# Moving four small routing constants to the end of on-chip memory in a hybrid decoder layer

## The chip, the cores and the metric

The kernel runs on one core of a Trainium2 chip. The metric is the time of one execution on the device in microseconds (us). Three runs of the kernel before gave 445.84 us in the median, from 444.77 to 447.06 us.

The core has a matrix engine (PE, whose weight loads the profile lists apart as PEld), a vector engine (DVE), an activation engine (ACT), a general engine (POOL) and a queue engine (SP) that issues nearly all DMA transfers. On-chip memory has 128 partitions; a buffer takes the same byte addresses in every partition, and all addresses here are bytes within a partition.

## The reference

Input is one sequence of 256 tokens with 1024 channels, float32. The layer is, cut to its core:

```
h = x + token_mixer(rms_norm(x))
    z = u @ w_in                    # 1024 -> 6144, split in six
    y_a = (rg_lru(conv4(u_rnn)) * gelu(u_gelu)) @ w_rnn_out
    y_b = silu(layer_norm(conv31(c_val * sigmoid(c_gate)))) @ w_conf_out
    mixer = (sigmoid(z_ga) * y_a + sigmoid(z_gb) * y_b) @ w_out
h = h + hierarchical_moe(rms_norm(h))
    # softmax over 4 groups, best group; softmax over its 8 experts, best two
    # 32 experts: (silu(t @ w_gate) * (t @ w_up)) @ w_down, hidden width 256
out = rms_norm(h)
```

## The kernel before

**The mixer.** Weights come in 36 panels of 1 MB (128 partitions, 8 chunks of 256 columns). A panel lands in one of four slots of the buffer `ring`. ACT writes a rounded copy (`weight_hi`, line 754) into another slot, and POOL (line 701), or now and then DVE (line 1026), replaces the panel by the difference. PE then makes three products for each of 8 chunks (lines 1519 to 1521): high weight by high operand, high weight by low operand, low weight by high operand. The weight, 128 columns, is loaded into PE; the operand, 256 columns, streams through. One chunk of output is thus 24 matmuls, and a panel has two: the first loads its weights from byte 0 of each 1024-byte piece of a slot, the second from byte 512. Operands are the mixer buffers `u_hi`, `u_lo`, `bufA`, `bufG`, `cpad`, `bufC` and `gateA`. Meanwhile DVE runs the 31-tap convolution, one tap at a time: line 1120 reads `cpad` at an offset that grows by 4 bytes a tap, adds into PSUM, and does so for eight chunks whose starts lie 1144 bytes apart.

**The routing.** After the mixer the kernel computes group and expert choices on DVE, with constants such as `desc` (descending numbers); PE ranks tokens with `tri_b` (a triangle of ones) and `ones_b` (ones), both bf16, in five matmuls (lines 1672 to 1676). `ident_b` spreads ranks over partitions (line 1803).

**The experts.** The expert weights are 96 pieces of 1 MB that go round 22 places: 12 in `ring`, 6 in `ring_high`, 2 in `extra`, and one each in `ring_gain` and `ring_out`. PE gathers tokens (line 1728), multiplies them by gate and up (line 1767: the token block `xslot` is loaded as weight, the expert's weight streams through, two or four experts at once in strips of the array), then down (line 1827), and scatters (line 1700). Before the experts, line 1630 sums squares on PE with eight matmuls that stream a single column of ones. SP issues the loads in order; each waits until its place has been read.

**What sets the order.** Every engine's instructions are written out by hand in the program, with semaphores between engines. There is no scheduler. Addresses are given out in the order in which buffers are declared, each size rounded up to 32 bytes. The mixer buffers and most expert buffers share one region, since the mixer is over when the experts need it; that region follows the small constants.

Summed in that order, `ring` starts at 16512, `extra` (shared with `hres` and `actT`) at 114816, then come the constants, and the shared region starts at 136000. The buffers of the region (`u_hi`, `u_lo`, `bufA` to `bufG`, `cpad`, `gateA`, `gateB`, `ring_high`, `ring_gain`, `hn`, `ring_out`, `xslot`, `y_hi`, `y_lo`, `sel`) begin whole multiples of 1024 bytes from its start. `ring` and `extra` start at remainder 128 when divided by 1024, the region at remainder 832.

Of the kernel before, what the change touches and what calls it, by code (L numbers as in the profile page):

```python
# [21 lines left out]
BF16 = mybir.dt.bfloat16  # L22
# [6 lines left out]
P = 128  # L29
# [10 lines left out]
NE = 32  # L40
# [123 lines left out]
def build(nc, x, g_mix, w_in, rnn_conv_w, rnn_conv_b, lru_w_r, lru_b_r, lru_w_i, lru_b_i, lru_a_param,  # L164
# [6 lines left out]
    def sb(name, shape, dt=F32, where=None):  # L171
        return (where or stack).enter_context(nc.sbuf_tensor(name, shape, dt))
# [15 lines left out]
    with stack:  # L188
# [9 lines left out]
        gcol = sb("gcol", [P, KC])  # L198
        ident = sb("ident", [P, P])
        ones = sb("ones", [P, P])  # L200
        tri_b = sb("tri_b", [P, P], BF16)
        ones_b = sb("ones_b", [P, P], BF16)
        order_e = sb("order_e", [1, NE], I32)
        stat = sb("stat", [P, 22])
        rounds = sb("rounds", [P, 1], I32)
        iota_s = sb("iota_s", [P, SLOTS])
        desc = sb("desc", [P, NE])
        slot_no = sb("slot_no", [P, 2])
        ident_b = sb("ident_b", [NE, NE], BF16)
        place_k = sb("place_k", [NE, 3])  # L210
        place_d = sb("place_d", [NE, NE])
        place_slots = sb("place_slots", [P, NE + NEXT])
# [51 lines left out]
        hid = sb("hid", [P, FE], F32, moe_mem)  # L264
        hidT = sb("hidT", [P, FC, P], F32, moe_mem)
        rankT = sb("rankT", [NE, T], BF16, moe_mem)
        gfin = ring[:, GFIN_SLOT, 0:D]

# [1600 lines left out]
```

How the kernel before makes its waits and increments, by code:

```python
        @block.sync  # L495
# [24 lines left out]
            def place_free(span, n):  # L520
                earlier = [m for m in same_place(n) if m < n]
                if earlier:
                    n = earlier[-1]
                else:
                    n = last_in(n)
                    span -= 1
                quad, part, second, _ = quad_part(n)
                pair = span * (PAIRS // SPANS) + 2 * quad
                if part < DOWN_ROWS:
                    sp.wait_ge((pe_gu_half, pe_gu)[part], pair + second + 1)
                else:
                    sp.wait_ge(pe_down, pair + (2 if part == DOWN_ROWS else second + 1))
            def placed(at):
                return nc.values_load(order_e[0:1, bass.ds(at, 1)], engines=[ENG.SP], min_val=0, max_val=NE - 1)
            order = [(seg, p) for p in range(SEG) for seg in (SEG_CVAL, SEG_CGATE)]
            order += [(seg, p) for seg in (SEG_RNN, SEG_GELU, SEG_GA, SEG_GB, 6, 7, 8) for p in range(SEG)]
            for k in range(NMIX):
                if k >= SEG:
                    sp.wait_ge(pe_chunk, KC + 2 * (k - SEG + 1))
                seg, p = order[k]
                if seg < 6:
                    src = win_v[:, :, seg * D + p * PN: seg * D + (p + 1) * PN]
# [29 lines left out]
                    load_unit(2 * LOW + k - K_YB + 1)  # L578
                if k == K_YB + 1:
                    sp.wait_ge(pe_sum, 2)
                    load_unit(2 * LOW + 2)
# [5 lines left out]
            sp.wait_ge(pe_chunk, KC + 8 * KC)
            for n in (2 * LOW + 4, 2 * LOW + 5):
```

## Time and profile before

| what | value |
|---|---|
| median of three runs | 445.84 us (444.77 to 447.06) |
| the profiled execution's own time | 442.92 us |
| span of its trace, first to last instruction | 440.1 us |
| granted TensorE clock, mean | 0.984 of 2.4 GHz |
| PE busy | 416.6 us (95%) |
| DVE, ACT, POOL busy | 236.5, 202.0, 156.4 us |
| bytes moved | 143.03 MB, 325 GB/s in the mean |
| chain that ended last | PE 51%, DVE 35%, DMA 4%, ACT 4% |

The profiled execution took 2.8 us beyond its span. The table's last line follows the work back from the end: which engine the end was waiting for, in shares of the span. An engine that is busy most of the time isn't for that reason the one that was waited for: during most of the first 158 us PE and DVE are both at work, while the chain lies on DVE. Ends of matmuls in such a trace are modelled, so it is their starts, and the length of a whole train of them, that tell how fast PE goes.

### The profile page before, as it was taken

The numbers are of one execution on the slowest core, as the hardware profiler recorded it, in microseconds if no ns is written. First come the engines' busy times: TensorE is split into PE (matmuls) and PEld (weight loads), VectorE is DVE, ScalarE is ACT, GpSimd is POOL, SyncE is SP. The second block draws the span as 40 slices with busy tenths as digits, with TensorE's granted clock in tenths as the row PEclk, the third lists the DMA queues.
The fourth block names the chain that finished last, engine by engine and source line by source line (L and its number), as shares of the span: only waits on it lengthen the run. The fifth ranks groups of instructions, "written<-read, shape, count | busy, mean of one in ns | idle before, by whom it ended". The sixth has DMA issues, their size and how long they took to land.

```text
span 440.1 us, 9389 instructions
## 1 busy us (share of the span) xinstructions
PE 416.6 (95%) x3722; PEld 341.2 (78%) x3722; DVE 236.5 (54%) x527; ACT 202.0 (46%) x344; POOL 156.4 (36%) x97
## 2 busy tenths in 40 slices
PE   8999999999999999999999899969789999999992
PEld 8899999998999999999987556634555575565751
DVE  2989999999999977985365121111102111211115
ACT  7774556849987499466152313210302033032123
POOL 4299998885999959007100000000000000000001
PEclk9999999999999999999999999998969999999998
DMA  8996888863676398979996999999999999999972
GB/s 294 295 288 221 293 292 290 294 239 97 149 233 201 113 373 287 333 243 363 407 375 234 420 418 421 418 414 417 421 421 418 422 414 421 422 419 420 413 288 97
DMA packets 58770, 143.03 MB, mean 325 GB/s; under 512 B 5044, under 2 KB 43964, under 8 KB 47976
## 3 DMA queue, kind: packets, MB, share of 16 engines
q1 hardware_dynamic: 58712, 142.44, 85.4%
q8 instruction: 29, 0.48, 0.4%
q14 instruction: 13, 0.11, 0.1%
q10 hardware_dynamic: 16, 0.00, 0.0%
HBM read 141.39 MB, written 1.05 MB: 324 GB/s over the span
## 4 chain that ended last, share of the span: by engine, by line
PE 51%; DVE 35%; DMA 4%; ACT 4%; SPq 2%; issue 2%; POOLq 0%; POOL 0%; ACTq 0%; DVEq 0%
DVE ps L1120 21%; PE ps L1767 14%; PE ps L1728 8%; PE ps L1827 6%; PE ps L1519 5%; PE ps L1520 5%; PE ps L1521 5%; DMA ring<-in_w_up 4%; PE ps L1700 3%; PE ps L1470 3%; DVE ps L1133 1%; ACT xslot L949 1%; SPq L537 1%; DVE cpad L1179 1%; DVE ps L1168 1%
## 5 line engine op out<-in xcount | busy, mean ns | idle before, releaser
L701 POOL TENSOR_TENSOR ring_r<-ring,ring_r 128x1024 fp32r<-128x1024 f32 x58 | 147.6, 2575 | 48.1 <-ACT ring_r L754 47.9
L1519 PE MATMUL ps<-u_hi,ring_r 128*128 128x256 f32 x368 | 102.2, 278 | 0.9 <-ACT bufC L842 0.5
L1520 PE MATMUL ps<-u_lo,ring_r 128*128 128x256 f32 x368 | 101.6, 276 | 0.0
L1521 PE MATMUL ps<-u_hi,ring_r 128*128 128x256 f32 x368 | 101.6, 276 | 0.0
L1120 DVE SCALAR_TENSOR_TENSOR ps<-cpad,par,ps 128x256 f32<-128x256 f32 x232 | 92.1, 482 | 1.1 <-ACT ps L787 1.1
L707 POOL TENSOR_TENSOR hres<-xslot,ring 128x512 f32<-128x512 f32 x1 | 1.3, 1269 | 223.7 <-ACT xslot L1008 223.7
L754 ACT ACTIVATE ring_r<-ring 128x2048 fp32r<-128x2048 f32 x34 | 65.3, 1920 | 11.3 <-DMA ring<-in_w_in 6.1
L1519 PEld LDWEIGHTS ps<-u_hi,ring_r 128*128 128x128 f32 x368 | 69.1, 188 | 1.7 <-ACT bufC L842 0.9
L1520 PEld LDWEIGHTS ps<-u_lo,ring_r 128*128 128x128 f32 x368 | 69.1, 188 | 0.0
L1521 PEld LDWEIGHTS ps<-u_hi,ring_r 128*128 128x128 f32 x368 | 69.1, 188 | 0.0
L1384 DVE SCALAR_TENSOR_TENSOR y_lo<-ps,wslot,y_hi 128x1024 fp32r<-128x1024 f32 x9 | 11.6, 1283 | 72.4 <-ACT y_hi L945 72.4
L949 ACT ACTIVATE xslot<-ps,gcol 128x128 f32<-128x128 f32 x80 | 24.0, 366 | 47.7 <-PE ps L1728 47.7
L1399 DVE TENSOR_REDUCE wslot<-ps 32x1 f32<-32x2 f32 (+1 forms) x32 | 5.0, 156 | 75.1 <-PE ps L1783 74.4
L1767 PE MATMUL ps<-ring,xslot 128*32 128x256 f32 (+1 forms) x512 | 39.5, 393 | 4.8 <-DMA ring<-in_w_up 4.8
L1728 PEld LDWEIGHTS ps<-sel,hn 128*128 128x128 f32 x320 | 37.2, 191 | 6.6 <-issue 6.3
L972 ACT ACTIVATE sgate<-ps 128x256 f32<-128x256 f32 x10 | 3.8, 384 | 81.8 <-PE ps L1767 81.8
L1728 PE MATMUL ps<-sel,hn 128*128 128x128 f32 x320 | 40.2, 281 | 0.0
L1767 PEld LDWEIGHTS ps<-ring,xslot 128*32 128x32 f32 (+1 forms) x512 | 23.8, 121 | 19.3 <-DMA ring<-in_w_up 5.7
L1519 PE MATMUL ps<-bufA_r,ring_r 128*128 128x256 f32 x128 | 36.0, 281 | 0.0
L1521 PE MATMUL ps<-bufA_r,ring_r 128*128 128x256 f32 x128 | 35.3, 276 | 0.0
L1827 PE MATMUL ps<-ring,hidT 128*32 128x512 f32 (+1 forms) x176 | 33.6, 598 | 0.9 <-ACT xslot L949 0.9
L1767 PE MATMUL ps<-ring_high,xslot 128*32 128x256 f32 (+1 forms) x320 | 25.1, 380 | 0.0
(285 smaller groups left out, 704.5 us busy)
## 6 DMA issues: line engine op xcount, KB each, us to landing
ring<-in_w_in SPq DMA_DIRECT2D x22, 1024.0 KB, 5.4
ring<-in_w_gate SPq DMA_DIRECT2D x16, 1024.0 KB, 12.3
ring_high<-in_w_gate SPq DMA_DIRECT2D x16, 1024.0 KB, 23.2
ring<-in_w_up SPq DMA_DIRECT2D x16, 1024.0 KB, 16.3
ring<-in_w_down SPq DMA_DIRECT2D x12, 1024.0 KB, 18.8
ring<-in_w_down SPq DMA_DIRECT2D x20, 512.0 KB, 13.1
extra<-in_w_up SPq DMA_DIRECT2D x8, 1024.0 KB, 25.7
ring<-in_w_rnn_out SPq DMA_DIRECT2D x4, 1024.0 KB, 5.0
```

The source lines that it names most:

```text
L701: gp.tensor_tensor(ring_r[:, MIX_SLOT + k % SEG, cols], ring[:, MIX_SLOT + k % SEG, cols], ring_r[:, HI_SLOT + k % SEG, cols].bitcast(F32) ...
L754: act.activation(ring_r[:, HI_SLOT + k % SEG, :], ring[:, MIX_SLOT + k % SEG, :], ACT.Copy).then_inc(act_whi, 1)
L949: return act.activation(xslot[:, chunk, :], gathered, ACT.Copy, scale=gcol[:, chunk:chunk + 1])
L1120: v.scalar_tensor_tensor(out=cpad[:, c, CONVW - 1:] if k == CONVW - 1 else conv_acc(i, j), in0=cpad[:, c, k:k + T], scalar=par[:, c, R_CCW ...
L1470: pe.matmul(ps[:, bank, 0:P], ones[:, :], ones[:, :], start=True, stop=True)
L1519: pe.matmul(dst, w_hi(k), x_hi(k), start=(k == 0), stop=False)
L1520: pe.matmul(dst, w_hi(k), x_lo(k), start=False, stop=False)
L1521: last = pe.matmul(dst, w_lo(k), x_hi(k), start=False, stop=(k == KC - 1))
L1700: last = pe.matmul(ps[:, 2 * tc + nn, :], selT[:, pair, tc * P:(tc + 1) * P], y[:, nn * 512:(nn + 1) * 512], start=False, stop=stop, skip_ ...
L1728: last = pe.matmul(dst, hn[:, tc, c * P:(c + 1) * P], sel[:, tc, pair * P:(pair + 1) * P].bitcast(F32), start=(tc == 0), stop=(tc == TC - 1))
L1767: last = pe.matmul(ps[width * j:width * (j + 1), 4, part * FE:(part + 1) * FE], xslot[:, k, j * width:(j + 1) * width], w[j][:, k, :], sta ...
L1827: last = pe.matmul(ps[width * j:width * (j + 1), 6 + nn, :], hidT[:, f, width * j:width * (j + 1)], w[j][:, at + nn * 512:at + (nn + 1) * ...
```

## The change

Four constants are declared after the last expert buffer instead of among the first constants: `tri_b` (256 bytes), `ones_b` (256), `desc` (128) and `ident_b` (64), together 704 bytes. They go to addresses 227968 to 228672. Everything declared between them and the region moves down by 512 to 704 bytes, and the region by 704, to 135296. Its remainder by 1024 is then 128, as that of `ring` and `extra`. No instruction is added, removed or moved on any engine; only addresses within instructions differ.

```diff
         ones = sb("ones", [P, P])
-        tri_b = sb("tri_b", [P, P], BF16)
-        ones_b = sb("ones_b", [P, P], BF16)
         order_e = sb("order_e", [1, NE], I32)
         stat = sb("stat", [P, 22])
         rounds = sb("rounds", [P, 1], I32)
         iota_s = sb("iota_s", [P, SLOTS])
-        desc = sb("desc", [P, NE])
         slot_no = sb("slot_no", [P, 2])
-        ident_b = sb("ident_b", [NE, NE], BF16)
         place_k = sb("place_k", [NE, 3])
...
         rankT = sb("rankT", [NE, T], BF16, moe_mem)
+        tri_b = sb("tri_b", [P, P], BF16)
+        ones_b = sb("ones_b", [P, P], BF16)
+        desc = sb("desc", [P, NE])
+        ident_b = sb("ident_b", [NE, NE], BF16)
         gfin = ring[:, GFIN_SLOT, 0:D]
```

## Rows read from the trace of the kernel before

**Rows 1.** The page: span, then clock and DMA rate in 40 slices of 11 us.
```profile
span 440.1 us, 9389 instructions
...
PEclk9999999999999999999999999998969999999998
...
GB/s 294 295 288 221 293 292 290 294 239 97 149 233 201 113 373 287 333 243 363 407 375 234 420 418 421 418 414 417 421 421 418 422 414 421 422 419 420 413 288 97
```

**Rows 2.** The page: shares of the chain that ended last, by engine.
```profile
PE 51%; DVE 35%; DMA 4%; ACT 4%; SPq 2%; issue 2%; POOLq 0%; POOL 0%; ACTq 0%; DVEq 0%
```

**Rows 3.** The chain in order of time: start us, us, what.
```profile
25.30 14.98 DVE ps L1120 x38
...
158.43 1.13 PE ps L1580 x4
...
301.95 18.95 DMA ring<-in_w_up
```

**Rows 4.** Stages: start:end us, length, busy us (count) by engine, PEclk, DMA share, GB/s.
```profile
24.80:98.60 73.80, 73.80 (x653) 73.80 (x652) 73.30 (x189) 44.04 (x57) 68.36 (x29) 1.00 0.82 278
98.60:106.10 7.50, 7.09 (x34) 5.82 (x32) 7.50 (x21) 7.25 (x18) 3.60 (x3) 1.00 0.45 140
106.10:158.00 51.90, 51.25 (x440) 50.67 (x440) 51.24 (x79) 40.10 (x52) 45.48 (x17) 1.00 0.57 178
158.00:222.00 64.00, 63.57 (x555) 63.35 (x556) 41.66 (x50) 38.44 (x58) 27.28 (x10) 1.00 0.89 333
```

**Rows 5.** PE in time, first matmuls of two chunks: start us, us, instruction.
```profile
27.89 0.28 PE L1519 MATMUL ps<-u_hi,ring_r 128*128 128x256 f32 x1
...
30.61 0.28 PE L1519 MATMUL ps<-u_hi,ring_r 128*128 128x256 f32 x1
```

**Rows 6.** Weight loads for matmuls that stream one column: in time, then their group.
```profile
222.56 0.97 PEld L1630 LDWEIGHTS ps<-ones,lnw 128*128 128x128 f32 x8
...
L1630 PEld LDWEIGHTS ps<-ones,lnw 128*128 128x128 f32 x8 | 1.0, 192 | 0.0
```

**Rows 7.** Line 1767 in two trains of four experts: start:end us, length, PE busy (count).
```profile
238.60:242.40 3.80, 3.66 (x64) 1.98 (x64) 1.00 0.88 295
413.25:417.00 3.75, 3.66 (x64) 1.98 (x64) 1.00 1.01 410
```

**Rows 8.** PE groups within these two trains: line, names, count | busy us, mean ns.
```profile
L1767 PE MATMUL ps<-ring,xslot 128*32 128x256 f32 x64 | 3.7, 380 | 0.0
...
L1767 PE MATMUL ps<-ring_high,xslot 128*32 128x256 f32 x64 | 3.7, 380 | 0.0
```

**Rows 9.** DVE's tap line: count, ns least/median/most, first and last start us.
```profile
L1120 DVE SCALAR_TENSOR_TENSOR ps<-cpad,par,ps x232: 474/482/490, 25.3 to 136.2; 128x256 f32<-128x256 f32 x116
```

**Rows 10.** DVE and POOL in time, around two wide DVE instructions.
```profile
113.47 2.28 DVE L1141 TENSOR_TENSOR bufD<-bufD,bufB 128x2048 f32<-128x2048 f32 x1
...
126.06 4.39 DVE L1146 SCALAR_TENSOR_TENSOR bufB<-bufB,bufA 128x2048 f32<-128x2048 f32 x1
...
125.90 6.81 POOL L701 TENSOR_TENSOR ring_r<-ring,ring_r 128x1024 fp32r<-128x1024 f32 x2 [0.74 <-ACT ring_r L754]
```

**Rows 11.** POOL's line 701: count, ns least/median/most, first and last start us.
```profile
L701 POOL TENSOR_TENSOR ring_r<-ring,ring_r x58: 2364/2406/4697, 18.9 to 208.8; 128x1024 fp32r<-128x1024 f32 x58
```

**Rows 12.** Windows of the steady weight stream, all engines; the last number is GB/s.
```profile
325.90:335.80 9.90, 9.68 (x64) 6.51 (x63) 1.48 (x4) 3.05 (x10) 0.00 (x0) 0.96 1.01 421
338.30:350.70 12.40, 12.40 (x92) 6.97 (x87) 2.69 (x6) 1.82 (x3) 0.00 (x0) 1.00 1.01 421
```

**Rows 13.** SP in time: issue start us, us, destination and source, count.
```profile
312.15 8.11 SPq L513 DMA_DIRECT2D ring_high<-in_w_gate  x4
```

**Rows 14.** Loads into `ring_high` issued from 300 to 420 us: issue to landing.
```profile
DMA to landing us min/median/max: 11.5/25.9/27.7
```

**Rows 15.** PE in time: one of the five matmuls that read the moved constants.
```profile
228.28 0.18 PE L1674 MATMUL ps<-mask,tri_b 128*128 128x32 bf16 x1
```

## The prediction

> **What bounds the kernel now.** I read the page first, then the chain in order of time, then the stages, then single instructions of the engines that the chain names. The span is 440.1 us and PE's clock is granted in full nearly throughout; a granted 1.0 is 2.4 GHz [rows 1]. The chain lies on PE for 51% of the span, on DVE for 35%, on DMA and ACT for 4% each [rows 2]. In time: from 25.3 us it runs along DVE's convolution taps, from 158.4 us on PE, and near 302 us it waits 18.95 us for expert weights [rows 3]. But PE has little to spare before 158 us either: of 73.8, 7.5 and 51.9 us it is busy for 73.80, 7.09 and 51.25, 1.1 us short of full [rows 4]. Up to 158 us PE and DVE bound the kernel side by side: one that grows slower costs at once, one that grows faster gains nothing alone. From 158 to 222 us PE is full and DVE is not, so there PE alone decides. From 242 to 418 us weights stream in at 413 to 422 GB/s [rows 1].
>
> **What the change can reach.** The constants are 256, 256, 128 and 64 bytes, 704 together, so the shared region starts at 135296 instead of 136000. From `ring` at 16512 that is 118784 bytes, 116 times 1024, where before it was 704 more. Every buffer inside the region keeps its distance to every other, and so do the slots of `ring`; only the distance between the two sets changes. All moves are multiples of 32 bytes, those of the large operands of 64. So any effect has to come from a wider pattern: two accesses that get in each other's way because their addresses agree modulo 128 or more. Four places can show that.
>
> **1. PE, weight load against stream.** In the mixer the weight comes from `ring`, the operand from the region. A panel's first chunk has its weights at remainder 128 by 1024, its second at 640, the operands lie at 832: distances of 704 and 192, both 192 by 512. After the change they are 0 and 512. A chunk that begins at 27.89 us and the next at 30.61 us are 2.72 us apart [rows 5], 113.3 ns for each of its 24 matmuls. That is the old distance alone. The new one stands in the expert stage: `xslot`, in the region, is loaded, and the stream comes from `ring` (as far off as before in the mixer) or from `ring_high`, in the region at a multiple of 1024 (as after). A train of 64 records from `ring` alone and one from `ring_high` alone [rows 8] take 3.66 us and 3.66 us [rows 7]. I take 0. The bound is what two equal rows of that resolution hide, 0.01 in 3.66 or 0.3%, over PE's 51% of the span, 224 us [rows 2]: 0.6 us either way.
>
> **2. DVE and ACT.** These read one set or the other, seldom both. DVE's tap line has 232 instructions whose starts spread over many remainders, eight chunks 1144 bytes apart and 4 bytes more with every tap. With PE, ACT, POOL and DMA at work beside it, the shortest takes 474 ns and the longest 490 [rows 9]. I take 0. If all of them moved by half that width, 8 ns, it would be 1.9 us either way.
>
> **3. DMA.** Loads into `ring` and into `ring_high` differ today as the old and the new place of the region do. Four to `ring_high` are issued from 312.15 us [rows 13] and land some 26 us later [rows 14], so a window from 338.3 us is theirs, while in one from 325.9 us loads to `ring` land. Both carry 421 GB/s [rows 12]. I take 0. The stream's own spread, 9 in 420 GB/s [rows 1], over the 18.95 us of waiting [rows 3] makes 0.4 us either way.
>
> **4. POOL against DVE.** At 126.06 us a wide DVE instruction takes 4.39 us, one of the same width at 113.47 us takes 2.28. The first met POOL's subtraction, at work since 125.90 us [rows 10]. POOL's slowest subtraction took 4.70 us, 2.29 more than the median [rows 11], which is just the length of the DVE instruction at 113.47. So one waits until the other has done and then goes at full pace: who comes first decides, not the address, and POOL's buffers, all in `ring`, stay where they are. I take 0. The lead at 126.06 us was 0.16 us, and nothing above moves a start by so much. If one meeting turned, it would be 4.39 less 2.28, 2.1 us, either way.
>
> **The constants themselves** are read by five matmuls of 0.18 us [rows 15], by a few DVE operations of the routing and by the small matmuls that spread ranks. I take 0; if the five doubled and nothing overlapped, it would be 0.9 us, and a gain is bounded by the same.
>
> **The sum** is 0 in each of the five parts. The profiled execution's own time stays 442.92 us: span 440.1 and 2.8 around it. It lies 2.9 us under the median of the runs, which shows how far one execution can stray; the forecast is for the median and so takes the median of before, 445.8 us.
>
> **Rivals.**
>
> *Faster, since a collision goes.* At one column a cycle 256 columns take 106.7 ns, and a mixer matmul takes 113.3. If the 6.6 ns between are a collision of the two reads that the new distance ends, the stage from 158 to 222 us, 24 chunks of 24 matmuls or 576, gains 3.8 us; before it DVE holds the pace. That gives 442.0 us. Against it: eight weight loads whose matmuls stream a single column, and so can hardly meet a stream, take 0.97 us, with 0.19 for one [rows 6]; less that one, seven follow at 111 ns. So most of the 6.6 is the pace of weight loads, whatever streams; what is left for a collision is 113.3 less 111, about 2 ns, or 1.2 us on 576. Only with a faster load as well would the whole 3.8 come.
>
> Here the Trainium skill would speak for the change. "TensorE: Matmul & The Clock Gate", section "Wait — 56ns, not 53.3ns?", puts a fixed cost of about 2.5 ns on a matmul at the full clock; by that figure 4.1 of the 6.6 ns would be unexplained and might go, an estimate of 2.4 us or 443.5 us in all. The rows give another reason for the rest, the 111 ns of a weight load, so I don't raise this rival's chance for it.
>
> *Slower, since a collision comes.* At the new distance load and stream begin at the same remainder, where before they were 192 bytes apart. The place is every mixer matmul, the price x ns each. From 24.8 to 158 us there are 653 and 440 matmuls of full stages [rows 4], with 1.1 us to spare, then 576: 1.67x less 1.1 us. It decides from 2.0 ns on (2.2 us); at 4 ns, 3.5% of a matmul, it is 5.6 us and the time 451.4 us. Against it stand the equal trains of [rows 7]. For it: those trains load narrow strips, 32 columns, and stream at half the pace, so they are not the mixer's own case.
>
> *Meetings of DVE and POOL fall otherwise.* Runs of one kernel may differ by that already. One that turns makes 2.1 us, 443.7 or 447.9 us, still within 0.5%; two in the same direction, 441.6 or 450.0, would not be. Against it: each needs a start moved by some 0.16 us, and no part above moves one.
>
> **How the numbers follow.** About what a measurement of this kernel can tell from no change is 0.5%, 2.2 us: its three runs lie 2.3 us apart. No effect has a chance of 0.80, a collision that goes 0.08, one that comes 0.07, two turned meetings 0.05, half to each side. A collision that goes in part stays below 2.2 us, but I count it as faster for simplicity. So faster 0.11 and slower 0.09 (0.08 and 0.07, each with half of the meetings, rounded), same 0.80. The bounds 0.6, 1.9, 0.4, 2.1 and 0.9 us don't depend on each other; the root of the sum of their squares is 3.1 us. All 232 taps moving together is an extreme, so I take the runs' half spread of 1.2 us in its place: the root of 0.6, 1.2, 0.4, 2.1 and 0.9 squared is 2.7. The range is 445.8 less and plus that, 443.1 to 448.5 us. It leaves out the full form of either collision and two turned meetings, under 2 in 10.
>
> **What would show it.** If the steps hold, the trace after has chunks 2.72 us apart in the mixer, 3.66 us for either train, taps of 474 to 490 ns and a stream of 413 to 422 GB/s, and a difference of span comes from DVE and POOL meeting otherwise from 113 to 168 us. Chunks under 2.70 us would speak for the first rival, from 2.77 us on for the second. If chunks change while trains stay alike, the step that failed is letting the trains stand for the mixer. Should the time move while all these stay, something that none of the parts holds has moved it.

## The result and the profile after

The changed kernel is slower: 453.05 us in the median of five runs (452.12 to 454.33), against 445.84 us (444.77 to 447.06, five runs) for the kernel before. The ratio is 1.0169, with a 95% interval from 1.0129 to 1.0209, so 1.7% slower. The forecast was no change, 443.1 to 448.5 us.

The profiled execution took 453.89 us where before's took 442.92: 11.0 us more, and its span grew by 10.9 us. The medians lie only 7.2 us apart; of the 3.8 us between, 2.9 are that before's profiled execution was a quick one of its kernel (one reason for this comes below, under e12), 0.8 that after's was a long one.

From the page of the changed kernel, the answers to [rows 1] and [rows 2]: span, DMA rate in 40 slices, and the shares of the chain that ended last.

```profile
span 451.0 us, 9389 instructions
...
GB/s 291 284 283 191 271 273 271 273 273 131 107 190 187 156 271 334 279 274 286 414 324 288 313 424 420 416 423 409 419 423 421 421 416 416 425 419 419 416 342 94
...
PE 77%; DMA 8%; SPq 4%; ACT 4%; DVE 3%; issue 1%; POOL 1%; POOLq 0%; ACTq 0%; DVEq 0%
```

The chain has moved from DVE (35% before, 3% now) to PE (51% before, 77% now). The number of instructions is the same and the end is later, so PE, now on 77% of the path, has most likely grown slower somewhere.

Where the time went is told by one marker. Line 1728, the gathering of tokens, is the first thing that PE does when mixer and routing are over. Its first start in the chain in order of time (start us, us, what), before:

```profile
229.89 3.93 PE ps L1728 x32
```

and after, with the wait for expert weights that answers to [rows 3]:

```profile
240.41 3.93 PE ps L1728 x32
...
312.28 20.82 DMA ring<-in_w_up
```

10.5 of the 10.9 us are there by 240 us. What follows, from the gathering to the end of the span, takes 210.2 us before and 210.6 after.

The stage windows of the changed kernel, answers to [rows 4] (start:end us, length, busy us and count of PE, PEld, DVE, ACT and POOL, PEclk, DMA share, GB/s):

```profile
24.80:98.60 73.80, 73.80 (x617) 73.80 (x617) 72.67 (x187) 42.32 (x57) 65.75 (x28) 1.00 0.78 264
106.10:158.00 51.90, 50.78 (x398) 49.40 (x397) 45.80 (x76) 42.25 (x63) 44.11 (x18) 1.00 0.51 156
158.00:222.00 64.00, 64.00 (x534) 63.89 (x533) 41.37 (x48) 40.30 (x57) 27.23 (x11) 1.00 0.84 305
```

In the first window PE is busy for all of the 73.80 us in both kernels and its clock is granted in full in both, but it starts 617 matmuls instead of 653: 5.8% more time for each. Busy time alone would have shown nothing here; the count does.

The first matmuls of two neighbouring chunks of the changed kernel, PE in time as in [rows 5]:

```profile
46.23 0.28 PE L1519 MATMUL ps<-u_hi,ring_r 128*128 128x256 f32 x1
...
49.11 0.28 PE L1519 MATMUL ps<-u_hi,ring_r 128*128 128x256 f32 x1
```

A chunk of 24 matmuls takes 2.88 us instead of 2.72, or 120.0 ns a matmul instead of 113.3. It is so in all 70 chunks of the mixer that are computed this way: 35 panels of two chunks, as the first of the 36 panels is multiplied without a split (line 1510). 1680 matmuls times 6.7 ns are 11.2 us; 10.5 of them show at line 1728, and for the rest there was room in the 1.1 us that PE had to spare [rows 4].

The rest is as before. The expert trains of line 1767, answers to [rows 7] (first the one from `ring`, then the one from `ring_high`):

```profile
249.10:252.90 3.80, 3.66 (x64) 1.98 (x64) 1.00 0.70 187
424.20:428.20 4.00, 3.66 (x64) 1.98 (x64) 1.00 1.01 412
```

DVE's taps and the two wide DVE instructions of the changed kernel, answers to [rows 9] and [rows 10] (count, ns least/median/most, first and last start us):

```profile
L1120 DVE SCALAR_TENSOR_TENSOR ps<-cpad,par,ps x232: 476/483/500, 26.1 to 138.2; 128x256 f32<-128x256 f32 x116
...
L1141 DVE TENSOR_TENSOR bufD<-bufD,bufB x1: 3804/3804/3804, 114.3 to 114.3; 128x2048 f32<-128x2048 f32 x1
...
L1146 DVE SCALAR_TENSOR_TENSOR bufB<-bufB,bufA x1: 3074/3074/3074, 129.4 to 129.4; 128x2048 f32<-128x2048 f32 x1
```

And the moved constants: `tri_b`, `ones_b` and `desc` are read in the routing, between the mixer's last chunk and line 1728; only `ident_b` is read behind it (line 1803, a median of 272 ns a matmul before and after). The last chunk's first matmul starts at

```profile
218.96 0.36 PE L1519 MATMUL ps<-bufA_r,ring_r 128*128 128x256 f32 x1
```

before, and after at

```profile
229.34 0.36 PE L1519 MATMUL ps<-bufA_r,ring_r 128*128 128x256 f32 x1
```

To line 1728 it is 10.93 us before and 11.07 after, and 0.13 of that is the last chunk itself, 2.70 us before and 2.83 after. Reading the constants at their new place costs at most the 0.01 us that is left.

### The profile page after: what moved, and what is told of

The parts are those of the page before. It is cut to its first block, busy times and chain, and to the rows that moved or that the text cites. A ratio compares the mean times of both kernels' runs of the same rounds, so it can differ in the third digit from the quotient of the medians.

```text
span 451.0 us, 9389 instructions
## 1 busy us (share of the span) xinstructions
PE 426.6 (95%) x3722; PEld 351.1 (78%) x3722; DVE 232.5 (52%) x527; ACT 201.8 (45%) x344; POOL 154.5 (34%) x97
## 4 chain that ended last, share of the span: by engine, by line
PE 77%; DMA 8%; SPq 4%; ACT 4%; DVE 3%; issue 1%; POOL 1%; POOLq 0%; ACTq 0%; DVEq 0%
PE ps L1519 14%; PE ps L1520 14%; PE ps L1521 14%; PE ps L1767 14%; PE ps L1728 8%; PE ps L1827 6%; DMA ring<-in_w_up 5%; PE ps L1700 3%; PE ps L1470 2%; DMA ring<-in_w_in 2%; DMA ring<-in_w_rnn_out 2%; ACT xslot L949 1%; SPq L560 1%; POOL ring_r L701 1%; SPq L537 1%
## 5 line engine op out<-in xcount | busy, mean ns | idle before, releaser
L701 POOL TENSOR_TENSOR ring_r<-ring,ring_r 128x1024 fp32r<-128x1024 f32 x58 | 145.6, 2542 | 63.0 <-ACT ring_r L754 62.9
L1519 PE MATMUL ps<-u_hi,ring_r 128*128 128x256 f32 x368 | 104.7, 285 | 1.6 <-ACT stat L715 1.0
L1520 PE MATMUL ps<-u_lo,ring_r 128*128 128x256 f32 x368 | 104.1, 283 | 0.0
L1521 PE MATMUL ps<-u_hi,ring_r 128*128 128x256 f32 x368 | 104.1, 283 | 0.0
L1519 PEld LDWEIGHTS ps<-u_hi,ring_r 128*128 128x128 f32 x368 | 70.6, 192 | 2.4 <-ACT stat L715 1.2
L1520 PEld LDWEIGHTS ps<-u_lo,ring_r 128*128 128x128 f32 x368 | 70.6, 192 | 0.0
L1521 PEld LDWEIGHTS ps<-u_hi,ring_r 128*128 128x128 f32 x368 | 70.6, 192 | 0.0
L1767 PE MATMUL ps<-ring,xslot 128*32 128x256 f32 (+1 forms) x512 | 38.2, 387 | 4.7 <-DMA ring<-in_w_up 4.7
L1519 PE MATMUL ps<-bufA_r,ring_r 128*128 128x256 f32 x128 | 36.8, 287 | 0.0
L1521 PE MATMUL ps<-bufA_r,ring_r 128*128 128x256 f32 x128 | 36.2, 283 | 0.0
```

The lines of the kernel that those rows point to most:

```text
L701: gp.tensor_tensor(ring_r[:, MIX_SLOT + k % SEG, cols], ring[:, MIX_SLOT + k % SEG, cols], ring_r[:, HI_SLOT + k % SEG, cols].bitcast(F32) ...
L1519: pe.matmul(dst, w_hi(k), x_hi(k), start=(k == 0), stop=False)
L1520: pe.matmul(dst, w_hi(k), x_lo(k), start=False, stop=False)
L1521: last = pe.matmul(dst, w_lo(k), x_hi(k), start=False, stop=(k == KC - 1))
L1767: last = pe.matmul(ps[width * j:width * (j + 1), 4, part * FE:(part + 1) * FE], xslot[:, k, j * width:(j + 1) * width], w[j][:, k, :], sta ...
```

## The experiments

The theory after this comparison: the pace of a mixer matmul hangs on how far the address of its weight (in `ring`) lies from that of its operand (in the region), modulo some power of two. Rivals: the region's place by itself, or the constants' new place, or the meetings of DVE and POOL. "Distance" below is operand's address less weight's, modulo 256; it is 192 before and 0 after. Most experiments are the changed kernel with a piece of unused memory, `shift`, ahead of the region; a number of `n` there is `4n` bytes. e1 and e13 ran several times beside the kernel before, the others once each, and their pace and the end of the mixer are read from the trace. The granted clock is 1.00 in all of them, from 24.8 to 98.6 us and from 158 to 222 us.

**e1: the old distance, the constants left in the new place.** 48 numbers are 192 bytes.

```diff
-        moments = sb("moments", [P, 2, 6])
+        moments = sb("moments", [P, 2, 6]); sb("shift", [P, 48])
```

> A pad of 192 bytes ahead of the shared region; the four constants stay at the end. The region then lies 192 past a multiple of 1024 from ring, so panel halves have distances 192 and 704 (512 less), the pair that the kernel before has, swapped. Theory D (distance between weight and stream decides): mixer matmuls return from 120.0 to 113.3 ns, chunks from 2.88 to 2.72 us, time back to about 446. Theory P (absolute place of the operands: remainder 128 slow, 832 good): the operands start at remainder 320, so nothing is known of it; anything from 113 to 120 ns would fit. Theory C (the constants' new place costs it): stays at 120.0 ns and about 453.

Measured: 447.31 us (446.52 to 450.33, six runs) against 444.66 (442.61 to 446.85, nine runs) for the kernel before on the same chip, 1.0072 with an interval from 1.0033 to 1.0111. So most of the loss is gone, but not all. The chunks of its profile tell why (PE in time):

```profile
46.33 0.28 PE L1519 MATMUL ps<-u_hi,ring_r 128*128 128x256 f32 x1
...
49.15 0.28 PE L1519 MATMUL ps<-u_hi,ring_r 128*128 128x256 f32 x1
...
124.09 0.28 PE L1519 MATMUL ps<-u_hi,ring_r 128*128 128x256 f32 x1
...
126.81 0.28 PE L1519 MATMUL ps<-u_hi,ring_r 128*128 128x256 f32 x1
```

One chunk takes 2.82 us, another with the same operands 2.72: 117.8 and 113.3 ns a matmul. Some 45 of the 70 chunks go at 117.8; line 1728 starts at 234.9 us, 5.0 later than before. 45 times 24 times 4.5 ns are 4.9 us, less what PE had to spare. Another 1.4 us arise at the start: PE begins its first such chunk 0.3 us later, and one wait near 22 us is 1.6 us instead of 0.5. The constants lie at the new place here, and from the last chunk's start to line 1728 it is 10.94 us, where the kernel before takes 10.93, so they cost nothing. That the old distance brings back the old pace is borne out; that one distance has two paces, none of the theories had foreseen.

**e2: everything moved, the new distance kept.** 168 numbers, 672 bytes, ahead of `ring` and of all that follows, so that `ring` and the region both start at remainder 800 by 1024.

```diff
-        ps = stack.enter_context(nc.psum_tensor("ps", [P, 8, 512], F32))
+        ps = stack.enter_context(nc.psum_tensor("ps", [P, 8, 512], F32)); sb("shift", [P, 168])
```

> A pad of 672 bytes ahead of ring moves ring, region and all else together: ring and operands both start at remainder 800 by 1024, their distance stays a multiple of 1024. Theory D: 120.0 ns per mixer matmul, as in the changed kernel. Theory P: near the kernel before (operands at 832), so about 113.3 ns. Theory C: 120.0 ns.

Measured: 456.21 us, line 1728 at 240.7 us, every chunk at 120.0 ns:

```profile
46.48 0.28 PE L1519 MATMUL ps<-u_hi,ring_r 128*128 128x256 f32 x1
...
49.36 0.28 PE L1519 MATMUL ps<-u_hi,ring_r 128*128 128x256 f32 x1
```

Neither `ring` nor the region starts where it did in the changed kernel, by 1024 or by 256, and the pace is the same. The distance is kept, the place is not.

**e3, e4, e5: what the distance is taken modulo of.** 512, 256 and 128 bytes ahead of the region: the line of e1 with 128, 64 and 32 numbers.

```diff
-        moments = sb("moments", [P, 2, 6])
+        moments = sb("moments", [P, 2, 6]); sb("shift", [P, 128])
```

> A pad of 512 bytes ahead of the region. Distances of the two panel halves become 512 and 0 where the changed kernel has 0 and 512. Theory D with a pattern of 512 bytes or less: 120.0 ns in both halves, chunks 2.88 us. Theory D with a pattern of 1024 or more, and a slow case in one half only, can't be, since both halves of the changed kernel are slow; so another result would speak for absolute place (P: operands at remainder 640).

> A pad of 256 bytes ahead of the region: distances 256 and 768, both 256 by 512. Theory D with a pattern of 512 bytes: like the kernel before or another intermediate value, 107 to 117 ns. Theory D with a pattern of 256 or 128 bytes: 120.0 ns in both halves. Theory P: operands at remainder 384, nothing known.

> Pad of 128 bytes: the region lies 128 past a multiple of 256 from ring. Runs so far: 0 by 256 gives 120.0 ns in every chunk, 192 by 256 gives 113.3 ns or 117.8 ns in whole stretches, as a train starts. If the pattern is 128 bytes wide or a divisor of it: 120.0 ns in every chunk, time about 454 to 456. If it is 256 wide: something else than a uniform 120.0, likely 113.3 or 117.8 ns, time 443 to 449.

Measured: 455.37, 454.7 and 448.33 us. The chunks of e3:

```profile
46.14 0.28 PE L1519 MATMUL ps<-u_hi,ring_r 128*128 128x256 f32 x1
...
49.02 0.28 PE L1519 MATMUL ps<-u_hi,ring_r 128*128 128x256 f32 x1
```

e3 and e4 go at 120.0 ns as the changed kernel does, e5 at 118.7. 512 and 256 are as slow as 0, 128 is a little faster: of these widths, the pattern repeats after 256 bytes and not after 128.

**e6, e7, e8, e10, e11: the other distances.** The line of e1 with 16, 8, 24, 56 and 40 numbers: 64, 32, 96, 224 and 160 bytes.

```diff
-        moments = sb("moments", [P, 2, 6])
+        moments = sb("moments", [P, 2, 6]); sb("shift", [P, 16])
```

> Pad of 64 bytes: distance 64 by 256 and by 128. Pattern 64 wide: excluded already, since 192 is a multiple of 64 and not slow. If only exact agreement by 256 (or 128) is slow: 113.3 or 117.8 ns, time 443 to 449. If nearness counts (load 64 bytes ahead of the stream still meets it): between 117.8 and 120.0 ns, over 450 us.

> Pad of 32 bytes. If what counts is a pattern of 64-byte pieces within 256 (or 128), 32 bytes is half a piece: trains between the two, or 120.0 ns for half of the overlap. If the pattern has pieces of 32 bytes or less, 113.3 or 117.8 ns as at 192. Time 443 to 456; the spacing decides.

> Pad of 96 bytes, an odd multiple of 32. With pieces of 64 bytes in 256 it stands between 64 and 128, and gives what these give or a mean; with a pattern of 128 it lies 32 bytes ahead of agreement and stands as far as a pad of 32 behind it. 113.3 or 117.8 ns if only exact agreement is slow; time 443 to 449 then.

> Pad of 224 bytes: 32 bytes ahead of agreement by 256. Spacings so far by distance modulo 256: 0 120.0; 32 116.7; 64 117.8 or 113.3; 96 120.0; 128 118.7; 192 113.3 or 117.8 ns. If 192 is good since the load stands a little ahead of the stream, 224 gives 113 to 118 ns; if near agreement is bad from ahead, 118 to 120 ns.

> Pad of 160 bytes, between 128 (118.7 ns) and 192 (113.3 or 117.8 ns). If the pattern repeats every 128 bytes, 160 should give what 32 gives, 116.7 ns; if every 256 it may give anything from 113.3 to 120.0 ns.

Measured: 448.48 (e6), 446.18 (e7), 454.56 (e8), 451.09 (e10) and 449.2 us (e11), beside 443.75 for a run of the kernel before. e6, at distance 64, has the two paces of e1 again, here in three stretches of 30, 13 and 27 chunks. A chunk of the first and one of the second (PE in time):

```profile
46.44 0.28 PE L1519 MATMUL ps<-u_hi,ring_r 128*128 128x256 f32 x1
...
49.26 0.28 PE L1519 MATMUL ps<-u_hi,ring_r 128*128 128x256 f32 x1
...
124.20 0.28 PE L1519 MATMUL ps<-u_hi,ring_r 128*128 128x256 f32 x1
...
126.92 0.28 PE L1519 MATMUL ps<-u_hi,ring_r 128*128 128x256 f32 x1
```

The first change falls between 100 and 111 us, where other matmuls stand between the chunks; the second where PE had waited for some 2 us. In the four traces that have both 113.3 and 117.8 ns (before, e1, e6, e12) every change falls where the train of matmuls was interrupted, and none within an unbroken train. e7, at distance 32, keeps one pace of 2.80 us a chunk:

```profile
45.08 0.28 PE L1519 MATMUL ps<-u_hi,ring_r 128*128 128x256 f32 x1
...
47.88 0.28 PE L1519 MATMUL ps<-u_hi,ring_r 128*128 128x256 f32 x1
```

e11, at 160, has 2.82 us from its third chunk on and 2.88 from the 49th to the 65th; the first two and the last five go at some 119 ns a matmul:

```profile
45.86 0.28 PE L1519 MATMUL ps<-u_hi,ring_r 128*128 128x256 f32 x1
...
48.68 0.28 PE L1519 MATMUL ps<-u_hi,ring_r 128*128 128x256 f32 x1
...
186.73 0.28 PE L1519 MATMUL ps<-cpad_r,ring_r 128*128 128x256 f32 x1
...
189.61 0.28 PE L1519 MATMUL ps<-cpad_r,ring_r 128*128 128x256 f32 x1
```

e11 and e2 together settle the place: the operands start at remainder 288 by 512 in both, and the chunks of `u_hi` go at 117.3 ns in e11, from the third on, and at 120.0 in e2. Nor does the weights' place decide alone: `ring` lies alike in all runs but e2, while the pace changes.

**e9: two distances in one execution.** 64 bytes behind `bufG`, with the gap between region and expert buffers widened to match. The operands `u_hi`, `u_lo` and `bufG` stay at distance 0; `cpad`, `bufC`, `gateA` and `bufA` go to 64.

```diff
-GAP = 40
+GAP = 40 + 16
...
-        MIXER = [("bufB", 0, KC * T), ("bufG", 0, KC * T), ("cpad", CONVW - 1, (KC + 1) * T), ("bufC", 0, KC * T),
+        MIXER = [("bufB", 0, KC * T), ("bufG", 0, KC * T + 16), ("cpad", CONVW - 1, (KC + 1) * T), ("bufC", 0, KC * T),
```

> Changed kernel with 64 bytes inserted inside the region, behind bufG: u_hi, u_lo and bufG stay at a multiple of 1024 from ring, cpad, bufC, gateA and bufA lie 64 further. If each matmul's own operand decides (weight load against its stream): chunks that stream u_hi and u_lo stay at 120.0 ns, chunks on cpad with bufC and on bufA with gateA (from about 180 us) drop to 117.8 or 113.3 ns as with the pad of 64, chunks on bufA with bufG in between; time 450 to 453. If something else of the layout decides (constants, other engines): all chunks stay at 120.0 ns.

Measured: 453.3 us. Chunks of `u_hi` with `u_lo`, of `bufA` with `bufG`, and of `cpad` with `bufC` (PE in time):

```profile
45.48 0.28 PE L1519 MATMUL ps<-u_hi,ring_r 128*128 128x256 f32 x1
...
48.36 0.28 PE L1519 MATMUL ps<-u_hi,ring_r 128*128 128x256 f32 x1
...
171.63 0.28 PE L1519 MATMUL ps<-bufA_r,ring_r 128*128 128x256 f32 x1
...
174.48 0.28 PE L1519 MATMUL ps<-bufA_r,ring_r 128*128 128x256 f32 x1
...
188.70 0.28 PE L1519 MATMUL ps<-cpad_r,ring_r 128*128 128x256 f32 x1
...
191.52 0.28 PE L1519 MATMUL ps<-cpad_r,ring_r 128*128 128x256 f32 x1
```

2.88 us for two operands at 0, 2.85 for one at 64 and one at 0, 2.82 for two at 64. In one execution, with everything else the same, each chunk goes by the distance of its own operands. That rules out a cause that would slow the whole mixer. Other engines are not needed for it either: in the changed kernel chunks go at 120.0 ns with POOL idle throughout (54th to 63rd chunk), with ACT idle (46th) and with DVE idle (52nd).

**e12: the kernel before once more.** No edit; the question is whether the two paces are its own too.

> The kernel before once more, for its trace alone: its runs spread from 442.6 to 447.1 us. If its trains too start in one of two states (113.3 or 117.8 ns, as the pad of 192 showed for the same distances), a run above 444 us has stages at 117.8 ns, and one near 442.9 has none, as the first profile. If the spread is of another kind, all chunks stand at 113.3 ns whatever the time.

Measured: 447.98 us, span 444.9, line 1728 at 231.9 us where [rows 5]'s profile has 229.9. Two pairs of chunks (PE in time):

```profile
44.58 0.28 PE L1519 MATMUL ps<-u_hi,ring_r 128*128 128x256 f32 x1
...
47.30 0.28 PE L1519 MATMUL ps<-u_hi,ring_r 128*128 128x256 f32 x1
...
182.41 0.28 PE L1519 MATMUL ps<-cpad_r,ring_r 128*128 128x256 f32 x1
...
185.24 0.28 PE L1519 MATMUL ps<-cpad_r,ring_r 128*128 128x256 f32 x1
```

2.72 and 2.83 us, where its first profile shows 113.3 ns in every chunk but the first half of the third, which goes at 117.7. This execution has 17 chunks in a row at 117.8 ns, from the 49th on, and four at the start. So the kernel before has both paces too. Of its 4.8 us over the other profile 2.0 are there at line 1728, and 1.6 of these arise in the 17 chunks: from the start of the 49th chunk to that of the 66th it is 48.6 us, where the first profile has 47.0. The other 2.8 arise in one wait for expert weights, 21.79 us in the chain of e12 where [rows 3] has 18.95:

```profile
303.96 21.79 DMA ring<-in_w_up
```

Why this load lands later is not known.

**e13: both good distances mixed.** Distances 64 and 192 are the only ones at which 113.3 ns was seen. Does it help to give the two operands of a chunk one each? The kernel before with 128 bytes behind `u_hi`: `u_hi` stays at 192, all that follow go to 64.

```diff
-GAP = 40
+GAP = 40 + 32
...
-        u_hi = sb("u_hi", [P, KC, T], F32R, mixer_mem)
+        u_hi = sb("u_hi", [P, KC, T], F32R, mixer_mem); sb("shift", [P, 32], F32, mixer_mem)
```

> Kernel before with 128 bytes inserted behind u_hi: u_hi stays 192 past a multiple of 256 from ring, u_lo and all mixer buffers behind it lie 64 past. Either distance alone gave 113.3 or 117.8 ns. If the state is set by how the train starts and both distances admit both states: chunks at 113.3 or 117.8 ns again in whole stretches, times spread over 443 to 449 as before, no gain. If a change of distance from matmul to matmul leaves only one of the states: all chunks of u_hi and u_lo at one value in each run; at 113.3 the median would be about 443, 2 to 3 us under before, at 117.8 or more about 448 or above.

Measured: 449.86 us (449.01 to 452.31, four runs) against 444.13 (442.45 to 447.84, seven runs), 1.0103 with an interval from 1.0024 to 1.0181. In its profile, which is of the longest of the four runs, all chunks go at 117.8 ns or a little below, such as these (PE in time):

```profile
45.64 0.28 PE L1519 MATMUL ps<-u_hi,ring_r 128*128 128x256 f32 x1
...
48.47 0.28 PE L1519 MATMUL ps<-u_hi,ring_r 128*128 128x256 f32 x1
```

It doesn't help: in this execution only the slower of the two paces is left. No layout that was tried beats the kernel before.

**All distances together.** The last column works out line 1728's start by the sum of the prediction's second rival, 1.67 us for each ns less 1.1, onto 229.9 us; the price is each run's mean over its 70 chunks less 113.3.

| distance | run | ns a matmul in the mixer | line 1728 starts, us | by the rival's sum |
|---|---|---|---|---|
| 192 | before | 113.3, in half a chunk 117.8 | 229.9 | |
| 192 | e12, before again | 113.3, in 21 chunks 117.8 | 231.9 | 231.1 |
| 192 | e1 | 113.3, in some 45 chunks 117.8 | 234.9 | 233.6 |
| 0 | after | 120.0 | 240.4 | 240.0 |
| 0 | e2, e3, e4 | 120.0 | 240.7, 240.3, 239.4 | 240.0 |
| 32 | e7 | 116.7 | 234.1 | 234.5 |
| 64 | e6 | 113.3, in 57 chunks 117.8 | 235.5 | 234.9 |
| 96 | e8 | 120.0 | 239.7 | 240.0 |
| 128 | e5 | 118.7 | 237.2 | 237.8 |
| 160 | e11 | 117.3, in 17 chunks 120.0, in 7 some 119 | 237.3 | 236.9 |
| 224 | e10 | 118.2 | 237.0 | 237.0 |
| 0 and 64 | e9 | 120.0, 118.9 and 117.7 by operands | 238.6 | 238.9 |
| 192 and 64 | e13 | 117.8 | 236.7 | 236.3 |

The sum holds within 0.8 us in all but e1, where it is 1.3 us short by the late start told there. One number, the pace of the mixer's matmuls, thus carries nearly all of what these layouts do to the start of line 1728.

**What stays open.** Which of the two paces a train takes at distances 64 and 192: it is fixed where the train starts or resumes, but what at that moment decides was not found. Why load and stream disturb each other: that their reads of on-chip memory meet is the natural reading of a pace that goes by the difference of two addresses, but no run shows the reads themselves. Whether full-pace matmuls of another shape feel the distance: line 1700's, of 512 columns, come four in a row, too few for a steady pace to show. And why the wait for expert weights near 305 us differs by some us between executions of one kernel.

## Why the prediction was wrong

**What bounds the kernel: right.** It said that PE has 1.1 us to spare and that one of PE and DVE that grows slower costs at once. The chain went from DVE to PE, and the sum built on this, 1.67x less 1.1, gives line 1728's start in all thirteen layouts within 1.3 us.

**What the change can reach: right.** Only the distance between `ring` and the region changes, and the effect goes by that distance modulo 256. It is not a matter of agreement alone, though: 96 is as slow as 0.

**Part 1, PE: this step failed.** It took 0 with a bound of 0.6 us either way; it measured 6.7 ns a matmul, 10.5 us at the mixer's end. The old distance was read rightly from the mixer. For the new one the expert trains stood in. Their distances were not quite those: the four experts of a train load 32 columns of `xslot` each, 128 bytes apart, so the train from `ring_high` stands at 0 and 128 by turns and the one from `ring` stood at 64 and 192. After the change both stand at 0 and 128 and still take 3.66 us. So they told the truth, but of another kind of matmul: one that streams at half pace, 64 records of 256 columns four abreast in 3.66 us, or 229 ns for each. A second line shows that this was no accident of the trains: line 1575 multiplies `bufB` by `gateB`, both in the region and so at distance 0 in both kernels, in fp32 at half pace. In e9, where `gateB` lies 64 bytes further, it stands at 192. Line 1575 before (count, ns least/median/most, first and last start us):

```profile
L1575 PE MATMUL ps<-bufB,gateB x32: 377/379/379, 98.6 to 105.3; 128*128 128x256 f32 x32
```

and after:

```profile
L1575 PE MATMUL ps<-bufB,gateB x32: 377/379/381, 103.8 to 110.5; 128*128 128x256 f32 x32
```

and in e9:

```profile
L1575 PE MATMUL ps<-bufB,gateB x32: 377/379/379, 103.1 to 109.8; 128*128 128x256 f32 x32
```

32 starts in 6.7 us are 31 steps of 216 ns in all three.
**Parts 2 to 4 and the constants: right in size, one reason fell.** The taps' median went from 482 to 483 ns, the steady stream carries 409 to 425 GB/s instead of 413 to 422, and the routing is 0.01 us longer beside its last chunk. The meetings of DVE and POOL did fall otherwise: 2.28 us became 3.80 at line 1141, and 4.39 became 3.07 at line 1146 [rows 10]. "Nothing above moves a start by so much" was wrong, since PE's pace moved starts by microseconds; but the two nearly cancel (1.52 less 1.32), and DVE is on only 3% of the chain.

**The rivals.** The second, a collision that comes, was right in place and form, and the price that it was worked out for was too small: 4 ns where 6.7 were measured. By its own sum 6.7 ns are 10.1 us, and onto the profiled execution's 442.92 us 453.0; the changed kernel's took 453.89. Onto the median of before the sum would give 455.9, 2.9 us too much, as that median is of executions slower than the profiled one. Its chance of 0.07 rested on the expert trains alone. The first rival is answered too: in no run did the pace fall below 113.3 ns, so none of the distances tried takes away the 6.6 ns above the columns' 106.7.

**The range** left out, as the prediction says, both collisions in full, and for PE its bounds held only part 1's 0.6 us. A bound from the mixer's own kind would have needed a row that did not exist; the price towards the slow side was open. The last part of the prediction did name the step: if chunks change while trains stay alike, what failed is letting the trains stand for the mixer. That is what the trace shows.

## What to carry to other kernels

When buffers of a matmul's weight and operand move, look at the distance of the two modulo 256 bytes, and at the starts of full-pace matmuls before and after: 6.7 ns in each of 1680 made this kernel 1.7% slower. A row can stand for another only if it loads the same resource at the same rate; two rows that are equal at half the rate bound nothing at the full one. And where PE is full in both kernels, compare counts in a fixed window, not busy time.

## What the runs showed of the hardware

- A matmul that streams 256 rounded columns against a 128-column weight load paces between 113.3 and 120.0 ns by the distance of its two operands modulo 256 bytes (the table has each), all at a granted clock of 1.00 (2.4 GHz). Page "SBUF — State Buffer" of the Trainium skill, section "Who interferes with whom", gives PE two independent read ports, one for the operand that streams and one for the weight load, and names the port pair of DVE and POOL as the only one contended for; by it the pace would be the same at every distance. The runs differ, and the measurement decides.
- At distances 64 and 192 a train has two steady paces, 113.3 and 117.8 ns, and in the traces keeps the one with which it starts or resumes. This is most of the 2.0 us by which line 1728 started at 229.9 us in one execution of the kernel before and at 231.9 in another.
- Matmuls of 256 columns at half pace showed no effect of the distance: 216 ns at distance 0 in both kernels and at 192 in e9. Their some 2.7 ns above the columns agree with the Trainium skill, "TensorE: Matmul & The Clock Gate", section "Wait — 56ns, not 53.3ns?", which puts a fixed cost of about 2.5 ns on a matmul at the full clock.
